# Eight opening pairs of column blocks, walked through their k steps side by side

**Profiler page.** The page is one execution under the profiler, slowest core; times in us unless marked ns, Lnnn a source line. Parts: engine busy times, 40 slices in busy tenths (PEclk is TensorE's granted clock), DMA queues, the critical chain, the costliest instruction groups (busy, mean ns, idle before and its releaser), DMA issues.

```text
span 3250.6 us, 27490 instructions
## 1 busy us (share of the span) xinstructions
PE 2676.2 (82%) x9628; PEld 1562.8 (48%) x9628; DVE 1613.5 (50%) x3060; ACT 984.7 (30%) x1796; POOL 1449.0 (45%) x1256
## 2 busy tenths in 40 slices
PE   4887789798999899969999867777777777777778
PEld 2576678566556567746557642223222222222223
DVE  4565654322342242333222387786884488444442
ACT  3543422444455344533224311111111111111111
POOL 1342332232002223201013357777777777777774
PEclk8899999899999999978999989999999999999999
DMA  4322202222001122101012269999999999999997
GB/s 183 113 95 85 96 15 87 69 66 70 20 20 46 59 68 78 47 26 39 14 65 90 72 231 409 409 409 407 409 400 409 409 410 398 408 409 410 409 409 308
DMA packets 183766, 664.52 MB, mean 204 GB/s; under 512 B 20176, under 2 KB 21584, under 8 KB 183504
## 3 DMA queue, kind: packets, MB, share of 16 engines
q0 software_dynamic: 147456, 536.94, 41.5%
q1 hardware_dynamic: 36176, 125.84, 11.8%
HBM read 660.60 MB, written 2.10 MB: 204 GB/s over the span
## 4 chain that ended last, share of the span: by engine, by line
DMA 21%; PE 14%; POOL 8%; DVE 6%; issue 4%; ACT 1%; ACTq 0%; DVEq 0%; POOLq 0%
PE three_banks L923 8%; DMA late_rows<-in_down,p_misc 7%; PE two_banks L923 7%; DMA early_rows<-in_up,p_misc 5%; DMA early_rows<-in_down,p_misc 4%; POOL late_rows L2405 4%; POOL early_rows L2405 4%; DMA late_rows<-in_up,p_misc 4%; DVE late_rows L2333 2%; DVE early_rows L2333 1%; DVE p_scr L1745 1%; DVE p_misc L2299 0%; DMA raw<-in_w_tiles 0%; ACT m_ga L1309 0%; DVE p_misc L2240 0%
## 5 line engine op out<-in xcount | busy, mean ns | idle before, releaser
L2373 POOL TENSOR_TENSOR w_low<-raw,w_high 128x1024 fp32r<-128x1024 f32 (+1 forms) x156 | 379.1, 2432 | 1239.6 <-ACT w_high L1309 1239.5
L923 PE MATMUL three_banks<-late_rows,p_misc 128*128 128x512 f32 x1088 | 537.5, 621 | 162.5 <-DMA late_rows<-in_up,p_misc 124.9
L923 PE MATMUL three_banks<-early_rows,p_misc 128*128 128x512 f32 x960 | 471.3, 619 | 147.1 <-DMA early_rows<-in_up,p_misc 107.3
L923 PE MATMUL two_banks<-x_high,w_high 128*128 128x512 f32 x1168 | 515.0, 441 | 52.0 <-ACT g_dec L1309 17.9
L923 PE MATMUL two_banks<-x_low,w_high 128*128 128x512 f32 x1168 | 474.6, 406 | 0.0
L923 PE MATMUL two_banks<-x_high,w_low 128*128 128x512 f32 x1168 | 473.8, 406 | 0.0
L2333 DVE CUSTOM_DVE_ANT_0 late_rows<-late_rows,two_banks 128x1024 f32<-128x1024 f32 x272 | 329.6, 1218 | 225.7 <-DMA late_rows<-in_down,p_misc 225.6
L923 PEld LDWEIGHTS three_banks<-late_rows,p_misc 128*128 128x128 f32 x1088 | 189.2, 191 | 502.1 <-DMA late_rows<-in_up,p_misc 316.6
L2333 DVE CUSTOM_DVE_ANT_0 early_rows<-early_rows,two_banks 128x1024 f32<-128x1024 f32 x240 | 290.9, 1218 | 206.8 <-DMA early_rows<-in_down,p_misc 197.2
L1309 ACT ACTIVATE p_misc<-const,p_misc 128x128 f32<-128x128 f32 x512 | 190.4, 398 | 623.3 <-PE three_banks L923 593.3
L923 PEld LDWEIGHTS three_banks<-early_rows,p_misc 128*128 128x128 f32 x960 | 166.9, 191 | 436.8 <-DMA early_rows<-in_up,p_misc 276.8
(11 more groups left out here) (331 smaller groups left out, 3171.2 us busy)
## 6 DMA issues: line engine op xcount, KB each, us to landing
raw<-in_w_tiles SPq DMA_DIRECT2D x162, 512.0 KB, 3.5
raw<-in_w_ada_T SPq DMA_DIRECT2D x48, 512.0 KB, 4.3
late_rows<-in_down,p_misc POOLq DMA_INDIRECT x272, 14.6
late_rows<-in_up,p_misc POOLq DMA_INDIRECT x272, 15.0
early_rows<-in_down,p_misc POOLq DMA_INDIRECT x240, 14.3
early_rows<-in_up,p_misc POOLq DMA_INDIRECT x240, 14.8
xT<-in_xT SPq DMA_DIRECT2D x1, 2048.0 KB, 10.9
g_q<-in_w_ada_T SPq DMA_DIRECT2D x1, 2048.0 KB, 16.2
```

The costliest lines, as they stand in the source:

```text
L923: return e.matmul(o, l, r, start=start, stop=stop)
L2373: e.tensor_tensor(low, raw_tile(slot, n), high.bitcast(F32), ALU.subtract).then_inc(*pool.done(("weights", m), ("raw_free", slot, use)))
```

**Timings so far.**

- measured, median of 3: 3256.44 us
- the profiled execution: 3252.36 us, span 3250.6 us
- PE busy: 2676.2 us (82%)
- DVE busy: 1613.5 us (50%)
- ACT busy: 984.7 us (30%)
- POOL busy: 1449.0 us (45%)
- mean granted clock of TensorE: 0.957 of full speed
- gather stage, 1933 to 3250 us: DMA share 1.01, 402 GB/s

**Computes.**

```python
h = _modulated_norm(x, norm_g[layer], shift, scale)      # "h1", "hq"
y = o.astype(h.dtype) @ w_out                            # "o1", "o2"
kv = hk @ w_kv                                           # "hk"
proj = h @ w_in                                          # "hq"
aq, ak, av, ... = split_columns(h @ w_in[l])             # "h3"
ml_b = hm @ w_branch_mlstm[l]                            # "hm"
x = x + mixed @ w_out[l]                                 # "mix"
q = (xb @ w_query)                                       # "h4"
```

**Change tried.** A new function `first_two` takes the first two column blocks of a linear together: both weights are taken first, then for each k part of the left side the step of the first block and the step of the second are emitted, and both banks are handed on at the end. The remaining blocks are as before, and their banks are drawn in the same turn as before, which the first two no longer advance. Eight linears use it. `weights` is given how far ahead it may split, and in `rotated` a sequence waits in the order for the one two before it.

```diff
-    def weights():
+    def weights(ahead=2):
...
-        while split[0] <= min(m + 2, len(tiles) - 1):
+        while split[0] <= min(m + ahead, len(tiles) - 1):
...
+    def first_two(x, after, banks):
+
+        two = [(weights(2 - i), o.that_bank(b)) for i, b in enumerate(banks)]
+        for k in range(KT):
+            for m, bank in two:
+                o.add("linear", m, k, k + 1, x, True, bank, landed[m])
+            o.tick()
+        for i, (m, bank) in enumerate(two):
+            after(i, bank)
+
+    def linear(n, x, after, lo=6, hi=8, opening=None):
+        if opening:
+            first_two(x, after, opening)
+        for i in range(2 if opening else 0, n // P):
...
-    linear(D, "o1", delta_out)
+    linear(D, "o1", delta_out, opening=(6, 7))
...
-    linear(D, "hk", normed("sb_k", 4, 6))
+    linear(D, "hk", normed("sb_k", 4, 6), opening=(6, 7))
...
-    linear(D, "hq", normed("sb_q", 6, 7), 7, 8)
+    linear(D, "hq", normed("sb_q", 6, 7), 7, 8, (7, 6))
...
-    linear(D, "o2", sb_out)
+    linear(D, "o2", sb_out, opening=(6, 7))
...
+            while i > 1 and (what, i - 2) not in seen:
+                yield
...
+            seen.add((what, i))
...
-    linear(D, "h3", rotated("at_q"))
+    linear(D, "h3", rotated("at_q"), opening=(6, 7))
...
-    linear(D, "hm", lambda i, bank: o.add("mix_ml", i, bank))
+    linear(D, "hm", lambda i, bank: o.add("mix_ml", i, bank), opening=(6, 7))
...
-    linear(D, "mix", add_branch)
+    linear(D, "mix", add_branch, opening=(6, 7))
...
-    linear(D, "h4", to_q, 2, 4)
+    linear(D, "h4", to_q, 2, 4, (2, 3))
```

More of the change, by code:

```diff
@@ L222, in weights @@
         return m
-    def linear(n, x, after, lo=6, hi=8):
-        for i in range(n // P):
+    def first_two(x, after, banks):
[10 more added lines that the diff above has]
+        for i in range(2 if opening else 0, n // P):
             m = weights()
```

**After the run.** Change in run time: +1.9%.

The changed kernel takes 3317.35 us, the median of four runs (3315.41 to 3320.62), against 3256.71 us for the kernel before, the median of four runs beside it. The ratio is 1.019, with a 95% interval of 1.0177 to 1.0203. The forecast was 3251.5 us with a range of 3245 to 3259: it named a small gain, and the kernel lost 61 us.

A forecast was written before the change was run, and what follows sets the result against it. The prediction took TensorE's waits for parts of a freshly normalised left side as the bound at the openings, with the linears on the path. Terms -2.5 -3 -0.4 -3 +0.9 +2 = -6, trimmed to -5, gave 3251.5 us, range 3245 to 3259.

The forecast's parts named there:

- The later start: At the stick-breaking beside `hq` and `sb_z`: it starts some microseconds later than in the kernel before.
- The absorbing: The later stick-breaking start costs nothing, its last product being at 1019 us while the linears go on to 1051.
- a little off for the reordered background work: Allowance on the whole sum for background work changing order: the gain goes from -6 to -5 us.
- The mechanism forecast there: At the openings, TensorE waits for normalised parts every 1.32 us; a step takes 0.70, so two blocks side by side fill waits.
- -2.5 us at `hk`: First two blocks of `hk` end 2.8 us earlier; the third waits some 0.3 us for its bank: 2.5 us net.
- about -3 at `hq` and at `h4`: About 3 us saved at each: `hq` also loses a single-bank wait, `h4` two 0.73 us waits before the scores.
- -0.4 at `h3`: At the `h3` opening 0.4 us saved, as its first steps run at the low clock and wait little.
- +2 at `o1`: At `o1` the second block waits for bank 7, free only at 611.36; the pair ends 2 us later.
- +0.3 at each of three others: At `o2`, `hm` and `mix` parts arrive fast enough, so nothing is saved and the bank wait costs 0.3 us each.
- its sentence on the other side: Delayed evacuations and later weight splits cost a microsecond or two at each of eight openings; with `o1`, 3263 us; slower 0.14.
- The gather stage only shifted: The gather stage after 1933 is bound by the DMA engines and only shifts.

**Why the prediction was wrong.**

**The main cause.** The loss comes from background work that the change does not touch. While `hq` and `sb_z` are computed, two lanes of stick-breaking run beside them, and a generator decides by its own step count where each of their items goes. Taking the first two blocks of `hq` side by side makes the first head ready later in that count, and from there the generator puts the logits of the two lanes 3 steps apart instead of 8, round after round. The kernel before with nothing but the start of the lanes held back by 10 steps, which gives it this order with no block side by side, took 3311.83 us against 3255.83: 56 of the 61 us. With the `hq` opening alone put back the changed kernel took 3257.33 us.

**Why that order is slow.** With the lanes in step, TensorE finishes a product of the second lane, runs the first lane's next logits and then needs the second lane's bank at once. The VectorE copy that empties it stands behind a scaling that waits for those logits. VectorE takes its instructions in order: the copy ran at 913.11 us, straight behind the scaling, although its product had ended at 908.3. The Trainium skill says the same in "PSUM — Partial Sum Buffer", section "Engine vs sequencer instructions": the queues of ScalarE, VectorE and GpSimd are strict FIFO; the trace agrees. TensorE waited 16.2 us in seven such places (2.3 us in one before). Behind every one of them the next eight matmuls ran at a mean granted clock of 0.50 to 0.68 and took 3.42 to 4.63 us, where the kernel before takes 2.42 without the wait. In the round shown the clock was at 1.2 GHz from 918.4 to 928.4 us, where a round of the kernel before stayed at 2.4 GHz; over the stage from the `hq` opening to that of `o2` it was 0.86 instead of 0.97, and of the 55 us more some 25 are standing still and 30 are the same matmuls at the lower clock. Moving only these copies ahead of the logits brought 30 us back (3287.68 us; 27 us against the kernel before beside it), 26 of them as shorter matmul time. The other half of the loss is mostly standing still, 41.6 us in the stage against 20.0 before. Its place is known, its cause within the order is not: what remains are waits for `s_flat` (the VectorE steps on the tile of a head's logits and weights), `s_q` and `s_z` (the ScalarE steps that empty the banks of the linear blocks), and no run took one of them away alone. They go with the order, since the order by itself brought all of the 56 us. Moving the first ScalarE step of each head ahead changed 1 to 3.6 us.

**The step of the prediction that failed.** It said that the stick-breaking starts some microseconds later, that its last product is at 1019 us while the linears go on to 1051, and that this is absorbed. The later start was right: the first logits come 26.8 us behind the opening of `hq` instead of 18.8. The absorbing was not, for it treats the stage as a fixed pattern that slides. The pattern changed: the last product came at 1090 us, 71 us later, and the linears came later with it, because they stand between the products in TensorE's order and wait in turn. The lateness as such is not the harm: with the lanes started 8 steps later still, but 8 steps apart from each other in four of eight rounds, the kernel took 3282.93 us, 34 us less than the change. The stage took 299 us with the three waits for a copy that were left, against 331 with seven and 276 with one before. No run has a later start and all of the old order, so a small cost of lateness is not excluded. The prediction had taken "a little off for the reordered background work", one microsecond, where the stage lost 55. The order could have been read before any run, by emitting it from both kernels and comparing the distance of the lanes.

**The openings themselves.** The mechanism forecast there exists, but it is small. The forecast was -2.5 us at `hk`, about -3 at `hq` and at `h4`, -0.4 at `h3`, +2 at `o1` and +0.3 at each of three others. The pieces of the trace, each from one opening to the next, give -1.0 for `hk`, -2.7 for `h4`, +8.7 for `h3`, +2.9 for `o1`, and +2.2, +0.3 and -1.8 for `o2`, `hm` and `mix`. The term that was too large at `hk` is the clock: the sum has two of the 16 steps at the low clock and 14 at 0.70 us, but in the trace five steps take 1.1 to 1.4 us each before the clock is up (three more than forecast, some 0.6 us each), and that takes 1.7 us from the 2.5. Before, the waits for the parts had covered this slow start. At `hq` the third block starts 6.1 us sooner behind the opening (11.86 us instead of 17.96), in part because the norm of the first head now comes behind it; this gain drowns in the 55 us. At `o1` the third block starts 2.0 us later (16.35 instead of 14.35), just the 2 forecast. The reason is also the foreseen one: a second bank that comes free 3.5 us after the first now holds back both blocks: the next matmul behind the first three started 3.48 us after the opening instead of 1.42 (at 611.89 us instead of 609.39). The figures for `o2` and `mix` carry the clock that their openings met: the first 5 us of `o2` ran at a granted clock of 0.50 instead of 1.00, those of `mix` at 1.00 instead of 0.67. With `hq` and `h3` put back `o2` opened at 1.00, and its piece took 60.47 us against 60.76 before.

**`h3` had the wrong sign.** It was counted as a small gain and costs 6.4 us: 3257.33 us with `hq` put back against 3250.91 with `h3` put back as well. Once TensorE is through with two blocks, the weight of the third isn't split yet, since ScalarE makes the tables for the rotation first; TensorE waited 6.59 us for it. Before, the second block and the head work between its steps had covered that time. The prediction had this kind of wait only in its sentence on the other side, a microsecond or two for each opening.

**What was right.** The remaining six openings together made a small gain: with `hq` and `h3` put back the kernel took 3250.91 us against 3255.83, ratio 0.9982 (0.9972 to 0.9992). The forecast's terms for these six add up to -2.6 us, and 4.9 were measured; that 3250.91 lies near the 3251.5 forecast for all eight is a coincidence. The gather stage only shifted: the first gather is issued 62 us later and the last 64 us later than before.

**What to carry to other kernels.**

Where one program order is generated from step counts, a change in one place changes the interleaving of everything behind it. Compare the emitted order of background work before and after (who follows whom, and at what distance) before summing the gains of the place that was edited. In an in-order engine, put what frees a bank ahead of work that waits for the engine that needs the bank; and price a new TensorE wait at more than its length: here seven waits of 2.3 us went with some 26 us of matmul time at the lower clock.

**What was not expected of the hardware.**

Taking away seven waits of 2.3 us for the copies, 16.2 us in all, made TensorE stand still only 3.6 us less (41.6 us against 45.2), and still brought 27 to 30 us: the granted clock of the stage rose from 0.86 to 0.91. So where TensorE stood still mattered more here than for how long in sum. Eight matmuls of the same shape took 2.42 us ahead of such a wait and 3.42 to 4.63 us behind it. Which property of these waits, their length or what runs around them, brings the clock down was not tested.
